# Reordered jobs around the feed-forward layers of a two-layer diffusion backbone: which product opens a part, where the norm's row is broadcast, and which engine makes one rounding remainder

## The diff under test

- In the second and third part of a layer, product 2 of the first pair runs ahead of product 1. The wait of the modulation loads is adapted to that.
- In the head, `norm_rb` (and `inv_root`, which feeds it) comes later: in the first layer behind rows 6 and 7 of tile 0, in the second behind those and row 4 of tile 1. The last two input blocks are normalised from PSUM and not from the copied row, so tile 3 waits for all four.
- The low part of `t4` (128 x 1288) is made by GpSimd, ahead of the low part of the last product of the head, and not by VectorE behind `up_left`.
- VectorE's and ScalarE's lists in the head are reordered in several places; in the first layer `normalise(2)` runs ahead of the copy of a modulation row.

```diff
--- before.py
+++ after.py
@@ -78,7 +78,7 @@
             jobs += [("H", t, half) for t in range(2 * HEAD) for half in range(2)]
             jobs += [("P", x, i) for x, i in FIRST]
         else:
-            jobs += [("P", 1, m0), ("P", 2, m0), ("P", 5, m0)]
+            jobs += [("P", 2, m0), ("P", 1, m0), ("P", 5, m0)]
         for i in range(m0 + (HEAD + 1 if p == 0 else 0), m0 + n - 1):
             jobs += [("P", 6, i), ("P", 2, i + 1), ("P", 7, i), ("P", 1, i + 1), ("P", 3, i), ("P", 5, i + 1),
                      ("P", 4, i)]
@@ -989,7 +989,7 @@
                 l, j_ = divmod(ADA_J[s // 4], 6)
                 at0 = j_ * D + 4 * P * j
                 src = w_ada[l][:, 2 * (s % 4):2 * (s % 4) + 2, at0:at0 + 4 * P]
-                sp.wait_ge(ada_mm, ada_done(s - 1) - (j if s > 24 and s - 23 not in (PARTS[1][0], PARTS[2][0]) else 0))
+                sp.wait_ge(ada_mm, ada_done(s - 1) - (j if s > 24 else 0))
                 sp.dma_start(side_in(j), src).then_inc(ada0_in[4 * j], 16)
 
             def load(slot, t, src, k=KD):
@@ -1298,7 +1298,7 @@
                 hidden(l, 0)
                 low_of(10)
                 low_of(11)
-                pool.wait_ge(comb_lo_dve, 5 * l + 3)
+                pool.wait_ge(comb_lo_dve, 4 * l + 3)
                 hidden_low(l, 0)
                 low_of(at)
                 low_of(at + 1)
@@ -1309,11 +1309,12 @@
                 low_of(at + 6)
                 comb_low(n, "t3", slice(0, 4), t32["t3"][:, :, :], 8)
                 low_of(at + 7)
+                comb_low(n, "t4", slice(0, 4), t32["t4"][:, :, :], 9)
                 low_of(at + 9)
                 hidden_low(l, 1)
                 hidden(l, 2)
                 low_of(at + 11)
-                pool.wait_ge(comb_lo_dve, 5 * l + 4)
+                pool.wait_ge(comb_lo_dve, 4 * l + 4)
                 hidden_low(l, 2)
                 low_of(at + 12)
                 low_of(at + 13)
@@ -1637,13 +1638,13 @@
             def comb_wait(l, x, k):
 
                 if x == 1:
-                    pe.wait_ge(comb_lo_dve, 5 * l + k // 2 + 1)
+                    pe.wait_ge(comb_lo_dve, 4 * l + k // 2 + 1)
                 elif x == 2:
-                    pe.wait_ge(comb_lo_pool, 4 * l + k // 2 + 1)
-                elif k == 0 and x in (5, 6, 4):
-                    pe.wait_ge(comb_lo_dve, 5 * l + {5: 3, 6: 4, 4: 5}[x])
+                    pe.wait_ge(comb_lo_pool, 5 * l + k // 2 + 1)
+                elif k == 0 and x in (5, 6):
+                    pe.wait_ge(comb_lo_dve, 4 * l + x - 2)
                 elif k == 0:
-                    pe.wait_ge(comb_lo_pool, 4 * l + {3: 3, 7: 4}[x])
+                    pe.wait_ge(comb_lo_pool, 5 * l + {3: 3, 7: 4, 4: 5}[x])
 
             def product(l, x, i):
 
@@ -1729,7 +1730,7 @@
                         elif t == 2 and l == 0:
                             pe.wait_ge(mod_done, 6)
                         elif t == 3:
-                            pe.wait_ge(hx_done, 4 * l + 3)
+                            pe.wait_ge(hx_done, 4 * l + 4)
                         elif t >= 4:
                             pe.wait_ge((gate_free, value_free)[value], FT * l + 1)
                     if k % 4 == 0:
@@ -1756,18 +1757,17 @@
                 if l == 0:
                     ada_steps(range(20, 22), own=4)
                 head_rows(l, 1, range(4))
+                head_rows(l, 0, range(6, 8))
+                if l:
+                    head_rows(l, 1, (4,))
+                norm_rb(n)
                 if l == 0:
-                    norm_rb(n)
-                    head_rows(l, 0, range(6, 8))
                     ada_steps(range(22, 24), own=4)
                     head_rows(l, 1, range(4, 7))
                     ada_turn(5, 5).then_inc(ada_cols, 1)
                     head_rows(l, 1, (7,))
                 else:
-                    head_rows(l, 0, (6,))
-                    norm_rb(n)
-                    head_rows(l, 0, (7,))
-                    head_rows(l, 1, range(4, 8))
+                    head_rows(l, 1, range(5, 8))
                 for t in range(2, 2 * HEAD):
                     head_rows(l, t, range(KD))
 
@@ -2314,8 +2314,8 @@
                 head_id(l, 1)
                 shifts(4)
                 high_b("b21", 4, 0)
+                shifts(6)
                 job_high(l, 8)
-                shifts(6)
                 high_b("b21", 4, 1)
                 head_id(l, 2)
                 high_t("t1", 1)
@@ -2334,8 +2334,8 @@
                 high_t("t2", 2)
                 job_high(l, at + 3)
                 head_id(l, 5)
+                high_of("b22", slice(0, 4), h32[:, 4:8, HW:WS], 8)
                 job_high(l, at + 4)
-                high_of("b22", slice(0, 4), h32[:, 4:8, HW:WS], 8)
                 high_t("t3", 3)
                 copy_p1(l, HEAD)
                 job_high(l, at + 5)
@@ -3037,7 +3037,6 @@
                     tap_sums(0)
             add_square(1, 7)
             low(1, 6)
-            inv_root(1)
             low(1, 7)
 
             def head_scale(l, t):
@@ -3076,8 +3075,7 @@
 
                 for s_, cols in RANGES:
                     n_ = cols.stop - cols.start
-                    row_ = bank(6 + s_, n_) if k < 6 else rrow[:, cols]
-                    ins = tt(h32[:, k:k + 2, cols], xT[:, k:k + 2, cols], bc(row_, 1, 2), ALU.mult)
+                    ins = tt(h32[:, k:k + 2, cols], xT[:, k:k + 2, cols], bc(bank(6 + s_, n_), 1, 2), ALU.mult)
                     (step(ins) if s_ == 0 else ins.then_inc(hx_done, 1))
 
             def comb_low(l, name, ks, src, hi_at):
@@ -3096,6 +3094,7 @@
                 n = 2 * l + 1
                 lo4, hi4 = slice(0, 4), slice(4, 8)
                 left, right = slice(0, HW), slice(HW, WS)
+                inv_root(n)
                 step(nc.vector.memset(rrow[:, PADS], -1.0))
                 inverse(n)
                 dve.wait_ge(mm_done, (T_E, T_END)[l])
@@ -3105,9 +3104,9 @@
                 dve.wait_ge(rrow_in, l + 1)
                 head_scale(l, 0)
                 normalise(l, 0)
+                normalise(l, 2)
                 if l == 0:
                     ada_row_out(5, 4)
-                normalise(l, 2)
                 head_taps(l, 0)
                 normalise(l, 4)
                 head_scale(l, 1)
@@ -3135,15 +3134,14 @@
                 chain_1(l, HEAD)
                 head_taps(l, 4)
                 head_scale(l, 5)
+                chain_1_low(l, HEAD)
+                head_taps(l, 5)
+                chain_2(l, HEAD)
                 comb_low(l, "t2", lo4, t32["t2"][:, :, :], 6)
-                head_taps(l, 5)
-                chain_1_low(l, HEAD)
-                chain_2(l, HEAD)
                 chain_3(l, HEAD)
                 chain_4(l, HEAD)
+                up_left(l, HEAD)
                 chain_2_low(l, HEAD)
-                up_left(l, HEAD)
-                comb_low(l, "t4", lo4, t32["t4"][:, :, :], 9)
                 up_left(l, HEAD + 1)
 
             def period(l, i):
@@ -3153,13 +3151,13 @@
                     up_sum(l, i)
                     up_right(l, i)
                     chain_1(l, i + 1)
+                    low_right(l, i)
                     chain_1_low(l, i + 1)
-                    low_right(l, i)
                     chain_2(l, i + 1)
                     chain_3(l, i + 1)
                     chain_4(l, i + 1)
+                    gate_taps(l, i)
                     chain_2_low(l, i + 1)
-                    gate_taps(l, i)
                     return
                 if i + 1 < m0 + n:
                     chain_1(l, i + 1)
@@ -3486,7 +3484,6 @@
             low(3, 6)
             dve.wait_ge(shift_hi, 4)
             tt(h_lo[:, 7, PADS], mod[:, 79, :], f32(h_hi[:, 7, PADS]), ALU.subtract).then_inc(shift_lo, 1)
-            inv_root(3)
             low(3, 7)
             ffn(1)
```

## The computation

```python
def rmsnorm(x, g):
    xf = x.astype(jnp.float32)
    y = xf * lax.rsqrt(jnp.mean(xf * xf, axis=-1, keepdims=True) + EPS)
    return (y * g.astype(jnp.float32)).astype(x.dtype)

def modulate(x, g, shift, scale):
    return rmsnorm(x, g) * (1 + scale[..., None, :]) + shift[..., None, :]

def conv_ffn(h, w_up, conv_w, conv_b, w_down):          # w_up (1024, 5632), w_down (2816, 1024)
    u = dwconv_centered(h @ w_up, conv_w, conv_b)
    g, v = jnp.split(u, 2, axis=-1)
    return (jax.nn.silu(g) * v) @ w_down

# per layer l, for the context (p) and the latent (s) tokens
...
    xs = xs + mod_s[5][..., None, :] * conv_ffn(modulate(xs, norm_ffn_g[l], mod_s[3], mod_s[4]), *ffn)
...
```

## Baseline

| | before |
|---|---|
| median of 3 runs | 1855.27 us (1854.52 to 1858.27) |
| profiled execution: its own time, span of the profile | 1858.27 us, 1856.5 us |
| granted TensorE clock, mean | 0.984 |
| TensorE busy | 1775.3 us (96%) |
| VectorE busy | 1046.4 us (56%) |
| GpSimd busy | 1012.7 us (55%) |
| ScalarE busy | 885.9 us (48%) |
| seven-product matmuls (L1687), busy, and idle before them | 487.1 us and 331.1 us, 10.6 us |

### Profiler output for the unedited kernel

One profiled execution on the slowest core, in us unless ns is written; L12 is line 12 of the kernel. 1 busy time (PEld: TensorE's weight loads), 2 busy tenths in 40 slices (PEclk: granted clock), 3 DMA queues, 4 the chain that ended last, 5 costly groups with the idle time before them and its releaser, 6 DMA issues. The chain is left out here.

```text
span 1856.5 us, 32513 instructions
## 1 busy us (share of the span) xinstructions
PE 1775.3 (96%) x12653; PEld 1660.9 (89%) x12653; DVE 1046.4 (56%) x1766; ACT 885.9 (48%) x1647; POOL 1012.7 (55%) x731
## 2 busy tenths in 40 slices
PE   7999999989999999989999999989999899999997
PEld 5888899879999999979989888868999899999997
DVE  4556654765266336455656657579437742762653
ACT  4345422655255326434585555667116642662552
POOL 2533365567356636636555555552766773674572
PEclk8999999999999999999999999999999999999999
DMA  9631155343254334442533433222522232322231
GB/s 363 202 133 39 34 195 183 91 131 114 77 168 144 91 120 151 145 126 56 153 125 91 126 113 104 91 87 62 152 76 58 63 102 58 91 81 85 63 89 77
DMA packets 263857, 209.37 MB, mean 113 GB/s; under 512 B 9848, under 2 KB 238237, under 8 KB 263069
## 3 DMA queue, kind: packets, MB, share of 16 engines
q1 hardware_dynamic: 262989, 204.70, 35.8%
q10 hardware_dynamic: 720, 2.62, 0.4%
HBM read 196.63 MB, written 10.67 MB: 112 GB/s over the span
## 5 line engine op out<-in xcount | busy, mean ns | idle before, releaser
L1687 PE MATMUL ps<-comb,w_hi 128*128 128x322 f32 x2128 | 487.1, 314 | 10.6 <-DVE su L2970 4.3
L1254 POOL TENSOR_TENSOR w_lo<-raw,w_hi 128x512 fp32r<-128x512 f32 (+1 forms) x234 | 300.2, 1287 | 333.6 <-ACT w_hi L2168 333.3
L1236 POOL TENSOR_SCALAR w_hi<-raw 128x512 fp32r<-128x512 f32 x158 | 244.7, 1566 | 428.1 <-PE ps L1369 259.4
L1687 PEld LDWEIGHTS ps<-comb,w_hi 128*128 128x128 f32 x2128 | 360.5, 189 | 22.9 <-POOL w_lo L1254 11.9
L1687 PE MATMUL ps<-comb,w_lo 128*128 128x322 f32 x1064 | 331.1, 311 | 0.0
L2168 ACT ACTIVATE w_hi<-raw 128x512 fp32r<-128x512 f32 (+1 forms) x234 | 141.5, 612 | 229.5 <-PE ps L1716 183.6
L1240 POOL TENSOR_TENSOR w_lo<-raw,w_hi 128x512 fp32r<-128x512 f32 x158 | 210.9, 1356 | 0.0
L1687 PEld LDWEIGHTS ps<-comb,w_lo 128*128 128x128 f32 x1064 | 201.0, 189 | 0.0
L2912 DVE SCALAR_TENSOR_TENSOR xT<-ps,mod,xT 128x128 f32<-128x128 f32 x112 | 56.6, 547 | 233.8 <-PE ps L1716 199.6
L1369 PE MATMUL ps<-h_hi,w_hi 128*128 128x324 f32 (+1 forms) x640 | 162.5, 335 | 4.4 <-DVE h_lo L3236 4.4
L1716 PE MATMUL ps<-g_hi,w_lo 128*128 128x324 f32 x704 | 161.5, 310 | 0.0
(11 more groups left out here) (427 smaller groups left out, 3675.8 us busy)
## 6 DMA issues: line engine op xcount, KB each, us to landing
raw<-in_ffn_w_up SPq DMA_DIRECT2D x176, 256.0 KB, 3.5
ada<-in_ada_w SPq DMA_DIRECT2D x20, 1024.0 KB, 10.2
ada<-in_ada_w SPq DMA_DIRECT2D x40, 512.0 KB, 4.9
raw<-in_ffn_w_down SPq DMA_DIRECT2D x80, 256.0 KB, 3.3
raw<-in_ssd_w_in SPq DMA_DIRECT2D x40, 512.0 KB, 4.0
R<-scr_acs SPq DMA_DIRECT2D x22, 512.0 KB, 5.6
raw<-in_att_w_in SPq DMA_DIRECT2D x16, 512.0 KB, 6.1
ada_att<-in_ada_w SPq DMA_DIRECT2D x8, 1024.0 KB, 7.1
```

What stands on the lines that cost most here:

```text
L1236: nc.gpsimd.tensor_scalar(w_hi[slot][:, a_:b_, :], raw[j][:, a_:b_, :], 1.0, None, ALU.mult).then_inc(w_hi_done, 1)
L1254: nc.gpsimd.tensor_tensor(job_lo_home(j, nk), job_src(job), job_hi_home(j, nk).bitcast(F32), ALU.subtract).then_inc(lo_pool, 1)
L1687: ins = mm(out, w[:, k, :], c[:, k, :], start=x in (1, 2, 3, 5) and (k, n_) == (0, 0), stop=x in (2, 3, 4, 5) and (k, n_) == (3, 2), skip_ ...
```

## Measured

Change in run time: +0.99%.

| | before | after |
|---|---|---|
| median of 4 runs | 1856.53 us | 1874.81 us (1871.45 to 1877.49) |
| ratio to before | | 1.0099, 95% interval 1.0081 to 1.0117 |
| span of the profile | 1856.5 us | 1875.7 us |
| TensorE busy | 1775.3 us | 1778.1 us |
| TensorE idle (span less busy) | 81.2 us | 97.6 us |

The change makes the kernel 18.3 us slower by the medians. Of the 19.2 us between the two profiled executions, 16.4 us are idle time of TensorE and 2.8 us are longer busy time for the same number of matmuls.

The account below looks back on a forecast made before the run. The prediction took TensorE, busy for 96% of the span, as the bound. Starts of parts 5.2, later broadcast 2.5 and GpSimd 2, less 2 for VectorE's relief, gave 7.7 us more: 1863.0 us, between 1858.5 and 1868.5 us.

Parts of the forecast that it names:

- TensorE bounds, and time comes from its gaps: Whole kernel: TensorE is busy for 96% of the span, so time can only come from its short gaps and their fillers.
- Product 2 first waits for the last residual: Starts of parts: TensorE waits until VectorE's residual is done, 1.3 us at each of four starts, 5.2 us slower.
- The broadcast of the norm's row comes later: Heads: scaling starts 1.6 us later in the second layer, TensorE waits at the chain's end; first layer 0.9 us; together 2.5 us.
- GpSimd gets the low part of t4: Heads: 2.95 us more GpSimd work delays the last product's remainder to near 1458.5 us; 1 us per head, 2 us slower.
- VectorE's relief by 1.5 us per head: Heads: VectorE no longer makes t4's low part, which gives back perhaps 1 us per head, 2 us.
- VectorE's new order: Heads: with VectorE's relief it might end waits sooner, a possible gain; no term of its own in the sum.
- its other case: Heads: VectorE's relief and order end waits sooner and spare a lower-clock stretch, outweighing the starts; 1851 us, chance of faster 0.06.
- The clock: Granted clock: no cost in the sum; only the faster case had a stretch at a lower clock spared.

## Looking back

### Why the prediction of 1863.0 us had the right side and less than half of the loss

The main cause of the miss was the order of the lists around the heads, VectorE's above all, which the engines run in order and to which the prediction gave no cost. All reorderings of VectorE's and ScalarE's lists, put alone into the kernel before, cost 0.39% (0.24 to 0.53%), 7.2 us, the largest part of the 18.3 us. Exchanging just two pairs of operations in the first period behind each head cost 0.24% (0.15 to 0.34%), 4.5 us, of these, when it was the only thing changed. In that period `low_right`, which waits for a TensorE product, was put ahead of the low part for the next product 5. In the trace of the full change it held VectorE for 4.25 us, the low part came 5.35 us after its sum and not 1.4 us, and TensorE then stood 1.18 us for it and 2.67 us for the low part for product 6, which had been put behind the gate's taps. Behind both heads together, TensorE's waits for these two low parts rose from 1.2 us to 8.5 us, while two others fell by 2.6 us. With all reorderings alone, its idle time before the seven-product matmuls rose from 10.6 us to 17.4 us; with the two pairs alone, to 12.8 us.

Point by point:

- **TensorE bounds, and time comes from its gaps.** Right. Its idle time rose from 81.2 us to 97.6 us, 16.4 us of the 19.2 us between the profiled executions; the remaining 2.8 us are longer busy time for the same matmuls.
- **Product 2 first waits for the last residual, 1.3 us at four starts, 5.2 us.** Right. The trace shows four waits of 1.2 us, 4.8 us. With this part alone the kernel took 0.32% (0.21 to 0.43%) longer, 5.9 us.
- **The broadcast of the norm's row comes later, 2.5 us.** The delay was right: in the second layer's head VectorE's first scale came 1.6 us later, as said, and with this part alone that head took TensorE 1.6 us longer. The path was not: TensorE does not pay at the end of the chain but mostly at tile 3, which now waits for all four pairs of normalised blocks and held it for 1.1 us. In the first layer a new wait of 0.7 us stands for the 0.9 us that was said. This part alone cost 0.21% (0.10 to 0.32%), 3.9 us, an interval from 1.9 to 5.9 us that holds the 2.5 us.
- **GpSimd gets the low part of t4, 2 us.** The remainder behind it ended where it was forecast, near 1458.5 us (1458.85 us, in a trace 0.4 us later at the head), and TensorE's waits for GpSimd in the seven products rose by 2.1 us. But other waits shrank there, and its whole idle time before these products rose by 0.6 us. This move alone cost 0.12% (0.03 to 0.22%), 2.2 us, with VectorE's relief in it: the forecast of the two together was nothing, so it is luck that the 2.2 us agree with the 2 us of this term.
- **VectorE's relief by 1.5 us per head gives 2 us back.** Wrong. The kernel in which only this low part was moved holds that relief, and it came out slower by 2.2 us; VectorE's low part for product 6 ran no earlier against the head than before. VectorE was busy for 56% of the span; what it lacked was not time but its operands in the order of its list.
- **VectorE's new order, which the prediction named only in its other case, as a possible gain, and put at nothing in its sum.** Wrong: with ScalarE's it is the largest loss, 7.2 us. The step that failed was to read the reordered lists as neutral, where the rows of VectorE's timeline show for each operation how long it waits. Before the change `low_right` at 1456.39 us already waited 1.56 us for TensorE, with a ready low part put ahead of it.
- **The clock.** The prediction counted no cost for it. In the profiled execution of the change, parts of all three stretches from 1417 to 1497 us ran at 1.2 GHz (granted clock 0.89, 0.94 and 0.92, against 0.94, 1.00 and 1.00 before). Over all runs the mean granted clock fell from 0.9863 (26 runs) to 0.9837 (21 runs), which, by an estimate from these (span times (1 - clock)), is up to 5 us of the loss. With all reorderings alone it was 0.9844 (5 runs), up to 3.6 us by the same estimate; with each of the other three parts alone it was 0.9860 or 0.9861. So about half of what the reorderings cost may be this, and the idle time that they add cannot simply be summed with it. The Trainium skill (TensorE: Matmul & The Clock Gate, "What's actually happening") describes the granted clock as binary, half rate or full rate. The trace agrees: from 1466.6 to 1470.0 us the granted clock was 0.50, and a single matmul with low parts took 0.47 us there, against 0.31 us at the full clock.

Not settled: which of the head's own reorderings makes the other 2.7 us (7.2 less 4.5 us). The trace names one wait that they bring, 1.8 us for the value's last taps, which in the trace of the full change stand behind a low part that waited 3.3 us for ScalarE; they were not run one by one. Nor is it settled how much of these 2.7 us is ScalarE's order and how much VectorE's, or what makes up the 3.9 us of the later row beyond the 2.3 us that its trace names. With the full change and only the order of that first period put back, the kernel took 1872.95 us, by the ratios 3.5 us less than the full change with overlapping intervals, so that in the full change the share of that order is not measured closely.

### What to carry to other kernels

In a kernel whose engines run fixed lists, read a reordering as a change of who waits behind whom: for each pair that changes places, take from the timeline how long the operation that is now first waits for its own operand, and what TensorE needs from the one behind it. An operation that waits for the bottleneck engine should not stand ahead of one that this engine needs next. Load shares (VectorE at 56%) say nothing here. And count the bottleneck's whole idle time, not one line of its waits: with the two pairs exchanged, the waits for the two low parts grew by 5.0 us, all idle time at these products by 2.2 us, and the kernel by 4.5 us, with a lower mean clock.

### What was not expected of the hardware

Waits of about the same length were followed by a lower clock in one place and not in another. Before, TensorE's wait of 2.16 us ahead of 1425.31 us was followed by a stretch with a mean clock of 0.83 (1425 to 1435 us), while a wait of 2.09 us ahead of 1454.30 us was followed by the full clock (1.00 from 1447 to 1477 us). After, the wait of 2.09 us ahead of 1466.25 us came 4.1 us behind another of 1.22 us, and the clock was 0.83 from 1465 to 1475 us. That earlier wait does not explain it: in the trace with only the two pairs exchanged, the two waits there were 0.82 and 2.10 us, against 0.81 and 2.09 us before, and yet the granted clock was 0.50 from 1457.4 to 1464.2 us, already before the first wait that the exchange adds (ahead of 1459.66 us). So which wait is followed by the lower clock differs between executions, and its cost is better read from the mean clock of many runs than from one trace.
